# Six low parts moved to GpSimd and a new order of norm and weight work behind w_out

### What is the reference?

```python
def rmsnorm(x, w):
    xf = x.astype(jnp.float32)
    y = xf * lax.rsqrt(jnp.mean(xf * xf, axis=-1, keepdims=True) + EPS)
    return (y * w.astype(jnp.float32)).astype(x.dtype)

def modulate(x, w, shift, scale):
    return rmsnorm(x, w) * (1 + scale[:, None, :]) + shift[:, None, :]

def sqrelu_mlp(h, w1, w2):
    a = jax.nn.relu(h @ w1)
    return (a * a) @ w2

for i in range(DEPTH):
    ...
    x = x + g1[:, None, :] * y          # y = o @ w_out of the mixer
    h = modulate(x, norm2_w[i], sh2, sc2)
    x = x + g2[:, None, :] * sqrelu_mlp(h, mlp_w1[i], mlp_w2[i])
```

### Which lines change?

For the two norms behind w_out, ScalarE takes the first token half's tiles 0 to 5 in two steps: it adds the shift in place in the scratch tile and then copies the sum to the high part. GpSimd subtracts the two for the low part. VectorE makes only the low parts of tiles 6 and 7, and it scales tiles between its updates, ahead of the weights' low parts. On TensorE the first half's spread moves from tile 5 to tile 2 of its block, and the second half's sums from behind tile 3 to behind tile 5. The order at the other turnovers stays.

```diff
+POOL_LOWS = 6
...
+            def upper_32(n, first, end, h, shift):
+
+                for k in range(first, end):
+                    at = KT + POOL_LOWS * (n // 2) + k + 1
+                    act.wait_ge(h_t, h_at(n, 0, k))
+                    S.activation(t_buf(0, k), t_buf(0, k), ACT.Identity,
+                                 bias=mod[:, shift + k:shift + k + 1]).then_inc(h_32, 1)
+                    act.wait_ge(h_32, at)
+                    S.activation(h[0][:, k, part(0)], t_buf(0, k), ACT.Copy).then_inc(h_hi, 1)
...
                 if from_w_out(n):
-                    for j in range(2):
-                        square_half(n, 1, 4 + j)
-                        hi_ahead(q0, j)
-                    upper(n, 0, 0, 3, h, shift)
+                    square_half(n, 1, 4)
+                    hi_ahead(q0, 0)
+                    upper_32(n, 0, 2, h, shift)
+                    square_half(n, 1, 5)
+                    hi_ahead(q0, 1)
+                    upper_32(n, 2, 4, h, shift)
                     square_half(n, 1, 6)
                     hi_ahead(q0, 2)
-                    upper(n, 0, 3, 6, h, shift)
+                    upper_32(n, 4, POOL_LOWS, h, shift)
                     square_half(n, 1, 7)
+                    upper(n, 0, POOL_LOWS, KT, h, shift)
                     hi_ahead(q0, 3)
+                    upper(n, 1, 0, KT, h, shift)
+                    return
...
+            def lower_tokens(n, h):
+
+                for k in range(POOL_LOWS):
+                    pool.wait_ge(h_hi, h_at(n, 0, k))
+                    G.tensor_tensor(h[1][:, k, part(0)], t_buf(0, k), h[0][:, k, part(0)].bitcast(F32),
+                                    ALU.subtract).then_inc(h_lo, 1)
+
+            half_root(1, 0)
+            lower_tokens(1, h1)
+            half_root(1, 1)
...
-                    between = {0: {5: lambda: sums(n, 0)}, 1: {5: lambda: spread(n, 0)}}.get(j)
+                    between = {0: {5: lambda: sums(n, 0)}, 1: {2: lambda: spread(n, 0)}}.get(j)
...
-                                    if th == 0 and k == 3:
+                                    if th == 0 and k == (5, 3)[pair]:
                                         (sums, spread)[pair](n, 1)
...
                 if from_w_out(n):
                     second(4)
+                    scaled_tokens(n, 0, 0, 2)
                     low_of(4)
-                    second(5)
+                    second_update(5)
+                    scaled_tokens(n, 0, 2, 4)
+                    second_added(5)
                     low_of(5)
-                    normed_tokens(n, 0, 0, 3, h, shift)
-                    second(6)
-                    normed_tokens(n, 0, 3, 6, h, shift)
-                    second(7)
-                    normed_tokens(n, 0, 6, KT, h, shift)
+                    second_update(6)
+                    scaled_tokens(n, 0, 4, 6)
+                    second_added(6)
+                    second_update(7)
+                    scaled_tokens(n, 0, 6, KT)
                     low_of(6)
+                    dve.wait_ge(h_lo, h_at(n, 0, POOL_LOWS - 1))
+                    lower_tokens(n, 0, POOL_LOWS, KT, h, shift)
+                    variance(n, 1)
                     low_of(7)
+                    for k in range(0, KT, 2):
+                        normed_tokens(n, 1, k, k + 2, h, shift)
+                    return
```

More of the change, by code:

```diff
@@ L739, in half_root @@
                 root(n_var, norm_at(n, th), 2, n_rst, 2 * th)
-            for n in (1, 2):
-                half_root(n, 0)
-                half_root(n, 1)
+            def lower_tokens(n, h):
[6 more added lines that the diff above has]
+            half_root(1, 1)
+            half_root(2, 0)
+            half_root(2, 1)
             for s in range(GROUPS):
@@ L747, in _ @@
                         root(f_var, 4 * s + 2 * w + i + 1, 8, f_rst, 16 * w + 8 * i)
-            for n in (3, 4):
-                half_root(n, 0)
-                half_root(n, 1)
+            half_root(3, 0)
+            lower_tokens(3, h3)
+            half_root(3, 1)
+            half_root(4, 0)
+            half_root(4, 1)
         @block.tensor
@@ L1243, in variance, with scaled_tokens @@
                 eps_var(ps[SUMS_BANK[n][th]][:, 0:2], 2, 2 * th).then_inc(n_var, 1)
-            def normed_tokens(n, th, first, end, h, shift):
+            def scaled_tokens(n, th, first, end):
                 if first == 0:
@@ L1254, in normed_tokens, with lower_tokens @@
                                            in1=ps[SPREAD_BANK[n][th]][:, 0:TH], op0=ALU.mult, op1=ALU.mult).then_inc(h_t, 1)
+            def normed_tokens(n, th, first, end, h, shift):
+                scaled_tokens(n, th, first, end)
+                lower_tokens(n, th, first, end, h, shift)
+            def lower_tokens(n, th, first, end, h, shift):
                 for k in range(first, end):
@@ L1456, in turnover, with second_update, second_added, second @@
                         added(SQ_AT[n] + t + 1, part(0))
-                def second(t):
+                def second_update(t):
                     dve.wait_ge(pe_blk, 4 * q0 + per * (t + 1))
                     update(t, (4 if from_w_out(n) else 6) + t - full_, part(1), gate)
+                def second_added(t):
                     if t < KT - 1:
                         added(SQ_AT[n] + KT + t - full_ + 1, part(1))
+                def second(t):
+                    second_update(t)
+                    second_added(t)
                 def low_of(t):
```

### What did one profiled run look like?

How to read it: one execution, slowest core, us unless ns; L and a number is a source line. 1 busy time by engine, 2 the same in 40 slices (tenths; PEclk the granted TensorE clock), 3 DMA queues, 4 the chain that set the end, 5 groups by cost and what they waited for, 6 DMA issues and landing times.

```text
span 1397.4 us, 21943 instructions
## 1 busy us (share of the span) xinstructions
PE 1370.4 (98%) x8152; PEld 1183.6 (85%) x8152; DVE 785.4 (56%) x1450; ACT 501.0 (36%) x772; POOL 161.6 (12%) x206
## 2 busy tenths in 40 slices
PE   7999999999999999999999999999999999999997
PEld 6789898989988888888899898987898888888887
DVE  7765756555686446663356667676656422344333
ACT  5614141313443212342236454544435321233220
POOL 7250505150000000000001202020000000000000
PEclk9999999999999999999999999999999999999999
DMA  9623333322375456552213222212213322323211
GB/s 373 247 91 121 121 122 124 128 66 61 99 248 183 151 200 223 202 199 91 103 63 139 74 92 64 104 61 62 75 61 109 102 91 90 105 90 103 93 60 61
DMA packets 47496, 169.44 MB, mean 121 GB/s; under 512 B 5168, under 2 KB 7344, under 8 KB 46912
## 3 DMA queue, kind: packets, MB, share of 16 engines
q1 hardware_dynamic: 46816, 164.21, 34.3%
q10 hardware_dynamic: 608, 4.23, 0.8%
HBM read 166.29 MB, written 2.13 MB: 121 GB/s over the span
## 4 chain that ended last, share of the span: by engine, by line
PE 92%; DVE 4%; ACT 1%; issue 1%; DMA 1%; POOL 0%; SPq 0%; POOLq 0%; DVEq 0%; ACTq 0%
PE bank L762 22%; PE bank L763 22%; PE bank L764 22%; PE bank L862 3%; PE bank L863 3%; PE bank L864 3%; PE bank L933 3%; PE bank L1127 2%; PE bank L1143 2%; PE bank L1113 1%; PE bank L952 1%; DVE scr L1252 1%; PE bank L1157 1%; PE bank L1158 1%; PE bank L1159 1%
## 5 line engine op out<-in xcount | busy, mean ns | idle before, releaser
L358 ACT ACTIVATE whi<-raw 128x1024 fp32r<-128x1024 f32 x204 | 215.3, 1055 | 259.3 <-PE bank L764 248.9
L1277 DVE TENSOR_TENSOR wlo<-raw,whi 128x1024 fp32r<-128x1024 f32 x205 | 252.6, 1245 | 15.3 <-ACT whi L358 15.3
L700 POOL TENSOR_TENSOR rst<-ssq,mhalf 128x8 f32<-128x8 f32 (+2 forms) x29 | 43.8, 1522 | 1107.9 <-DVE ssq L1230 932.7
L1539 DVE TENSOR_TENSOR scr<-scr 128x512 f32<-128x512 f32 x64 | 44.3, 691 | 121.2 <-ACT scr L527 121.2
L762 PE MATMUL bank<-h1hi,whi 128*128 128x512 f32 (+1 forms) x288 | 107.5, 373 | 0.8 <-DVE h1lo L1257 0.7
L763 PE MATMUL bank<-h1lo,whi 128*128 128x512 f32 (+1 forms) x288 | 107.4, 373 | 0.0
L762 PE MATMUL bank<-h3hi,whi 128*128 128x512 f32 (+1 forms) x288 | 106.5, 370 | 0.8 <-DVE h3lo L1257 0.7
L764 PE MATMUL bank<-h3hi,wlo 128*128 128x512 f32 (+1 forms) x288 | 107.3, 373 | 0.0
L763 PE MATMUL bank<-h3lo,whi 128*128 128x512 f32 (+1 forms) x288 | 106.9, 371 | 0.0
L763 PE MATMUL bank<-a0lo,whi 128*128 128x512 f32 (+1 forms) x288 | 106.1, 369 | 0.0
L764 PE MATMUL bank<-h1hi,wlo 128*128 128x512 f32 (+1 forms) x288 | 106.0, 368 | 0.0
(11 more groups left out here) (254 smaller groups left out, 3157.0 us busy)
## 6 DMA issues: line engine op xcount, KB each, us to landing
raw<-stream SPq DMA_DIRECT2D x208, 512.0 KB, 4.1
mring<-mod_rows SPq DMA_DIRECT2D x80, 512.0 KB, 3.6
modf<-mod_rows SPq DMA_DIRECT2D x16, 512.0 KB, 15.5
fb<-negf ACTq DMA_DIRECT2D x4, 1024.0 KB, 5.2
x<-x_t SPq DMA_DIRECT2D x4, 512.0 KB, 6.0
out_t<-x SPq DMA_DIRECT2D x8, 256.0 KB, 2.2
wf<-w_forget SPq DMA_DIRECT2D x1, 512.0 KB, 5.0
par<-params SPq DMA_DIRECT2D x1, 86.0 KB, 2.0
```

The costliest lines, as they stand in the source:

```text
L358: S.activation(whi[:, j, :], raw[:, j, :], ACT.Copy).then_inc(w_hi, 1)
L700: G.tensor_tensor(rst[:, at:at + n], ssq[:, at:at + n], mhalf[:, 0:n], ALU.pow).then_inc(done, 1)
L1277: V.tensor_tensor(wlo[:, j, :], raw[:, j, :], whi[:, j, :].bitcast(F32), ALU.subtract).then_inc(w_lo, 1)
L1539: V.tensor_tensor(scr[j % 2][:, :], scr[j % 2][:, :], scr[j % 2][:, :], ALU.mult).then_inc(ff_sq, 1)
```

### How fast was the old version?

| | before |
|---|---|
| median of 3 runs | 1395.2 us (1394.53 to 1396.47) |
| the profiled execution | 1399.09 us, span 1397.4 us |
| TensorE busy | 1370.4 us (98%) |
| VectorE / ScalarE / GpSimd busy | 785.4 / 501.0 / 161.6 us |
| granted TensorE clock, mean | 0.99 |

### What did the forecast say?

TensorE, busy 98% of the span, was taken as the bound. Idle with tails 1.8 plus clock 3.4 gave 5.2 us per turnover, 10.4 in all: 1395.2 - 10.4 = 1384.8, stated as 1385.2 us, range 1383.4 to 1390.0.

### Faster or slower?

About level: a run takes 0.36% less time than it did.

| | before | after |
|---|---|---|
| median, 8 runs each | 1395.32 us (1392.70 to 1398.71) | 1389.82 us (1387.38 to 1390.89) |
| ratio, 95% interval | | 0.9964 (0.9953 to 0.9975) |
| the profiled execution | 1399.09 us, span 1397.4 us | 1389.20 us, span 1387.4 us |
| TensorE busy | 1370.4 us | 1363.9 us |
| VectorE / ScalarE / GpSimd busy | 785.4 / 501.0 / 161.6 us | 780.6 / 505.3 / 174.5 us |

The medians are 5.5 us apart; the forecast was 10. The two traced executions are 9.9 us apart. Both numbers are real, and the difference between them is what had to be explained.

A forecast was written before the change was run, and what follows sets the result against it.

The forecast's parts named there:

- The waits: At each turnover behind w_out TensorE idles 1.46 us, about 1.8 with matmul tails, for a low part, then the last square.
- the clock's term: Behind the idling at each turnover: granted clock 0.50 for five microseconds, 0.85 for five more; 3.4 us to win back.
- 10.4 us: Forecast saving at both turnovers behind w_out, 5.2 us each from idle and clock; the second was taken as the same.
- the sum of 1384.8: Whole kernel: 1395.2 less 10.4 us saved at the two turnovers; the stated forecast was 1385.2 us.
- a low part on GpSimd: First six low parts at the turnover: 0.86 us a tile, against 0.7 us in which six matmuls consume one.
- the margins of 0.5 to 2 us: First turnover: low parts 4 and 5 ready about 356.6, wanted 357.3 and 358.0; square near 356.5, sums wanted 358.7.
- The strongest way to the other side: Turnovers: GpSimd well over 0.86 us beside VectorE, clock falls, 1 us more waiting per site, 1398 us; chance of slower 0.04.

### Why was the prediction right in its direction and wrong in its size?

**The main cause of the measured outcome.** The new order on VectorE and ScalarE takes away most of TensorE's waiting at the two turnovers behind w_out: the wait of 0.7 us for a low part goes, and the one for the last square falls from about 0.75 to 0.54 us. With that order alone, VectorE making all low parts and TensorE's sums and spread left in their old places, the kernel took 1390.12 us against 1395.23 us, a ratio of 0.9960 (0.9946 to 0.9974); the whole change measured 0.9964 (0.9953 to 0.9975). The second wait goes altogether where TensorE's sums stand behind tile 5. At a full clock the waiting at the two turnovers is worth 4.8 to 5.3 us by the traces, of 5.5 us between the medians.

**The waits: right in kind, put too low in size.** The prediction said that TensorE idles about 1.8 us at each turnover, first for a low part of the normed activations, then for the last square, and that both waits go. They went: in the trace after, TensorE is busy 5.00 of the 5 us from 355 where it had 3.54, with no wait left at either turnover.

**The step that failed: the clock's term, 3.4 us at each of two turnovers.** The prediction took the fall of the granted clock to 0.50 behind the waits (the 1.2 GHz level), seen in one trace, as a cost of every execution. It is a cost of some. Traces of the old order on VectorE and ScalarE show it at both turnovers of the first execution of before, at none of the two in each of two further ones, at none in an execution with TensorE's two moves alone, and at the one old turnover of an execution with the change at the other. The wait of about 0.7 us for the low part was in every one of them, and the clock fell at three of their nine turnovers in the old order. So the wait alone does not decide whether it falls, and how often it does is not settled by five traces. Of the 65 timed executions of the kernel before, eight took 1398.6 us or more, as the first traced one did; whether those are the ones with both falls is not shown.

The Trainium skill, "TensorE: Matmul & The Clock Gate", Part 1, says that the window over which the chip looks at TensorE's activity "doesn't reset when your kernel starts", and that one and the same kernel so measures a different number of slow matmuls at its start. Traces of one program with and without the fall are of that kind, though in the middle of the kernel, and no run here shows the mechanism.

**What stands in its place.** In the second trace of before, with the clock at 1.00 at both turnovers, TensorE idles 1.08 + 0.72 us at the first (355 to 365 us) and 1.46 + 0.23 us at the second (1025 to 1035 us), 3.5 us. Each of the three waits at a turnover also costs a matmul's tail, 0.28 us of duration less 0.12 us from start to start, so 6 x 0.16 = 1.0 us. That estimate of 4.5 us can be checked. TensorE's sums of the first token half's squares are a mark that every trace has, and between the mark of the first turnover and that of the last norm the clock falls at the turnovers or nowhere:

| trace of | first turnover to second | second to last norm | clock fell at |
|---|---|---|---|
| before, first | 672.40 us | 360.21 us | both |
| before, second | 669.22 us | 358.37 us | neither |
| before, third | 669.71 us | 358.34 us | neither |
| TensorE's two moves alone | 669.01 us | 357.86 us | neither |
| the change at the second turnover alone | 671.91 us | 355.93 us | the first, in its old order |
| the whole change | 666.87 us | 355.93 us | neither |
| the new order with all low parts on VectorE | 667.36 us | 355.44 us | neither |
| the same with TensorE's sums and spread in their old places | 667.32 us | 356.73 us | neither |

Against the two traces of before at full clock the change gains 2.4 to 2.8 us at the first turnover and 2.4 at the second, 4.8 to 5.3 us in all, which is nearly the whole 5.5 us between the medians; traces of one program differ by up to 0.5 us in such a stretch. So the waits are worth more than the 1.8 us a turnover of the prediction. Against the first trace of before, with both falls, it gains 5.5 and 4.3 us. Within one program the fall itself costs 2.7 to 3.2 us at the first turnover and 1.9 at the second, less than the 3.4 us of the prediction even where it happens; this is net of the third wait, 0.2 to 0.3 us, which only the traces at full clock have. With the new order on VectorE and ScalarE alone 0.5 and 0.8 us of the gain are missing, where the wait for the last square is left.

**The number that was there to see.** The prediction subtracted 10.4 us, the cost of a particular execution, from the median. But that execution took 1399.09 us, 3.9 us above the median of 1395.2 and above the slowest of the three timed runs, 1396.47. Subtracted from its own time the sum gives 1399.1 - 10.4 = 1388.7 us, and the traced execution of the changed kernel took 1389.2. That this comes out so near is partly luck, as the waits were put too low and the fall too high. The stated 1385.2 us also lies 0.4 above the sum of 1384.8 without a reason. The range, 1383.4 to 1390.0, held the median of 1389.82 us only at its end.

**GpSimd: not what paid.** The prediction priced a low part on GpSimd by a row of the same size at 0.86 us, and left open that a busy VectorE could stretch it. The median was 0.834 us, and one of the six took 1.788 us. The last landed 0.8 us later than laid out, and TensorE wanted it 0.3 us after that: the margins of 0.5 to 2 us were nearly used up, and it did not wait. With all low parts on VectorE in the new order the kernel took 1389.36 us, ratio 0.9961 (0.9947 to 0.9975), so moving them off VectorE bought nothing that these runs can measure. The strongest way to the other side, waits of about 1 us more at each turnover because of GpSimd, did not come.

**TensorE's own moves: nearly nothing alone.** With the later sums and the earlier spread alone the kernel took 1393.41 us against 1394.52 us, ratio 0.9992 (0.9980 to 1.0003); the wait for the sums was gone, the wait of 0.70 us for the low part of tile 3 stayed, and waits of 0.33 us for tile 6 and 0.54 us for the weights' low part had come up behind.

### What carries over to other kernels?

Where one trace shows a slow stretch behind a short wait, compare the traced execution's own time with the median of the timed ones before you price it: a saving read from an execution is subtracted from that execution's time. Count the waits themselves in full, and the clock's fall only as often as several traces show it. To price one place from two traces, compare the time between two marks around it and not the spans: the eight traces here reach the first turnover between 342.15 and 345.44 us, in code that all of them share. When an order and a change of engine come together, try the order alone first; here it was the whole gain that the timed runs can tell, with twelve instructions of GpSimd fewer.

### What did the runs show of the hardware that was not expected?

**The same program with and without a fall of the clock.** Three traces of one program, spans 1397.4, 1393.2 and 1393.9 us. Behind two waits of under 1 us each the clock was at 0.50 from 360 to 365 us in the first execution. Behind the same waits it stayed at 1.00 in the other two, where it dipped at 290 to 310 us instead (0.93 and 0.90 in two stretches of 10 us in one, 0.95 and 0.88 in the other). Between the two turnovers' marks the one with the falls took 2.7 to 3.2 us longer than the others. Why it falls here in one execution and there in another is open.

**GpSimd beside VectorE.** The inverse root of 128x2 took 0.70 us in the old order, where VectorE had nothing to do beside it, and 1.61 us in the new one, where VectorE subtracted one tile of 128x1024 from another at the same time (359.53 to 360.74 us). One low part of 128x256 took 1.788 us beside the same subtraction (355.61 to 356.83 us), others from 0.732 us. The Trainium skill, "SBUF — State Buffer", section "SBUF: two separate sides", says that the two engines share a pair of ports under an exclusive lock, and that a VectorE operation with two inputs in SBUF, if it starts first, keeps a GpSimd operation that reads SBUF out for its whole length. These two delays, 0.9 and 1.0 us beside a 1.2 us operation, agree with it: the low part ended 0.60 us after the subtraction and the root 0.56 us after it, near the 0.73 and 0.70 us that each takes when it is not held up. Beside VectorE's scaling, which reads a bank of PSUM (354.83 to 355.69 us), a low part took 0.743 us.
